# Gate products of a recurrent layer in rounded passes, and a shorter low-rank product in a gated linear attention layer

**Trace summary.** How to read it: one execution, slowest core, us unless ns; L and a number is a source line. 1 busy time by engine, 2 the same in 40 slices (tenths; PEclk the granted TensorE clock), 3 DMA queues, 4 the chain that set the end, 5 groups by cost and what they waited for, 6 DMA issues and landing times.

```text
span 1758.1 us, 20741 instructions
## 1 busy us (share of the span) xinstructions
PE 1742.9 (99%) x8017; PEld 1431.7 (81%) x8017; DVE 1082.4 (62%) x1536; ACT 776.2 (44%) x1216; POOL 866.1 (49%) x375
## 2 busy tenths in 40 slices
PE   9999999999999999999999999999999999999998
PEld 8888778888888888888888888877877888888787
DVE  4794543776356589944565357487867960358843
ACT  5524435343234344554342234455545542455542
POOL 4343223577446669934466446544544544334321
PEclk9999999999999999999999999999999999999999
DMA  6232112344334423222344333533332333242111
GB/s 208 76 95 90 61 41 80 99 129 156 96 97 132 147 81 103 78 64 92 96 132 150 99 99 120 156 110 95 96 96 84 96 96 101 77 116 76 57 60 48
DMA packets 113154, 175.11 MB, mean 100 GB/s; under 512 B 12864, under 2 KB 39104, under 8 KB 113056
## 3 DMA queue, kind: packets, MB, share of 16 engines
q1 hardware_dynamic: 113056, 173.79, 32.3%
HBM read 170.09 MB, written 2.10 MB: 98 GB/s over the span
## 4 chain that ended last, share of the span: by engine, by line
PE 90%; DVE 7%; ACT 2%; issue 1%; DMA 0%; DVEq 0%; SPq 0%; ACTq 0%
PE bank L713 27%; PE bank L715 27%; PE bank L714 27%; PE bank L1115 2%; PE bank L1059 1%; DVE bank L2328 1%; PE bank L899 1%; PE bank L917 1%; PE bank L799 1%; DVE conv_toeplitz L462 1%; PE bank L1259 0%; PE bank L1274 0%; DVE gla_g L2671 0%; PE bank L907 0%; DVE gla_middle L2672 0%
## 5 line engine op out<-in xcount | busy, mean ns | idle before, releaser
L2820 POOL TENSOR_TENSOR w_lo<-w_raw,w_hi 128x1024 fp32r<-128x1024 f32 (+1 forms) x310 | 785.6, 2545 | 845.3 <-ACT w_hi L1367 845.0
L1367 ACT ACTIVATE w_hi<-w_raw 128x1024 fp32r<-128x1024 f32 (+1 forms) x310 | 323.4, 1054 | 518.4 <-PE bank L715 408.6
L713 PE MATMUL bank<-x_hi,w_hi 128*128 128x512 f32 (+1 forms) x1264 | 502.2, 397 | 1.0 <-DVE conv_u L2369 0.7
L715 PE MATMUL bank<-x_hi,w_lo 128*128 128x512 f32 (+1 forms) x1264 | 492.5, 390 | 0.0
L714 PE MATMUL bank<-x_lo,w_hi 128*128 128x512 f32 (+1 forms) x1264 | 492.0, 389 | 0.0
L713 PEld LDWEIGHTS bank<-x_hi,w_hi 128*128 128x128 f32 (+1 forms) x1264 | 236.8, 187 | 55.3 <-issue 6.3
L714 PEld LDWEIGHTS bank<-x_lo,w_hi 128*128 128x128 f32 (+1 forms) x1264 | 236.9, 187 | 52.7 <-issue 3.8
L715 PEld LDWEIGHTS bank<-x_hi,w_lo 128*128 128x128 f32 (+1 forms) x1264 | 236.7, 187 | 50.3
L713 PE MATMUL bank<-w_hi,f_hi 128*128 128x512 f32 x480 | 187.6, 391 | 0.1
L715 PE MATMUL bank<-w_hi,f_lo 128*128 128x512 f32 x480 | 186.9, 389 | 0.0
L714 PE MATMUL bank<-w_lo,f_hi 128*128 128x512 f32 x480 | 186.8, 389 | 0.0
(11 more groups left out here) (348 smaller groups left out, 2338.2 us busy)
## 6 DMA issues: line engine op xcount, KB each, us to landing
w_raw<-in_mlp_w SPq DMA_DIRECT2D x144, 512.0 KB, 3.8
w_raw<-in_even_w_in SPq DMA_DIRECT2D x48, 512.0 KB, 3.8
w_raw<-in_dsa_w_in SPq DMA_DIRECT2D x28, 512.0 KB, 3.6
w_raw<-in_odd_w_in SPq DMA_DIRECT2D x24, 512.0 KB, 3.7
w_raw<-in_conv_w_pw SPq DMA_DIRECT2D x32, 256.0 KB, 3.0
w_raw<-in_even_w_out SPq DMA_DIRECT2D x16, 512.0 KB, 3.8
w_raw<-in_dsa_w_out SPq DMA_DIRECT2D x8, 512.0 KB, 3.7
w_raw<-in_mlp_w SPq DMA_DIRECT2D x16, 256.0 KB, 3.1
```

The source lines that it names most:

```text
L713: e.matmul(o, sh, mh, start=first, stop=False)
L715: m = e.matmul(o, sl, mh, start=False, stop=last)
L1367: e.activation(hi, src, ACT.Copy).then_inc(*w_hi.up(u))
L2820: e.tensor_tensor(lo, src, hi.bitcast(F32), ALU.subtract).then_inc(*w_lo.up(u))
```

**Timings so far.**

| | us |
|---|---|
| device time, median of 3 runs (1759.7 to 1760.26) | 1760.24 |
| profiled execution | 1760.25 |
| its span | 1758.1 |
| TensorE busy | 1742.9 (99%) |
| VectorE / ScalarE / GpSimd busy | 1082.4 / 776.2 / 866.1 |
| TensorE's waits after 1100 us, in all | 3.4 |
| of these: for masked scores of VectorE, once | 1.4 |
| of these: for states of VectorE, once | 0.7 |
| ScalarE rounds 1024 columns of weights | 1.05 |

**Computes.**

```python
def rg_lru(u, gate_w, gate_b, lam, reverse):
    ...
    gates = jax.nn.sigmoid(jnp.einsum('bshi,ghij->gbshj', uh, gate_w) + gate_b[:, None, None])
    r, i = gates[0].reshape(...), gates[1].reshape(...)
    log_a = -RG_C * r * jax.nn.softplus(-lam)
    a = jnp.exp(log_a)
    b = jnp.sqrt(-jnp.expm1(2.0 * log_a)) * (i * uf)
    # h[s] = a[s] * h[s-1] + b[s], forwards or backwards
    ...

def even_layer(...):
    h = rmsnorm_2(x, norm_pre)
    xa, za, xb, gb, gc, zb = jnp.split(h @ w_in, [...], axis=-1)
    ua = centred_dwconv(xa, conv_w, RG_CONV_LEFT) + conv_b
    ya = rg_lru(ua, ..., False) + rg_lru(ua, ..., True)
    ya = ya * jax.nn.silu(za)
    yb = gb * centred_dwconv(gc * xb, sc_w, SC_CONV_LEFT) * jax.nn.silu(zb)
    return x + rmsnorm_2(jnp.concatenate([ya, yb], axis=-1) @ w_out, norm_post)

def odd_layer(...):
    q, k, v, r, lr = jnp.split(rmsnorm_2(x, norm_pre) @ w_in, [...], axis=-1)
    z = jnp.einsum('bsdr,drk->dbsk', lr.reshape(bsz, seq, 2, 16), w_gate_lr) + b_gate
    log_alpha = jax.nn.log_sigmoid(z) / 16
    o = gla_chunked(q, k, v, log_alpha[0]) + gla_chunked(reversed, log_alpha[1])   # 4 heads, chunks of 64
    y = (rmsnorm_2(o, head_norm_g) * jax.nn.silu(r)) @ w_out
    return x + rmsnorm_2(y, norm_post)
```

**Modification.** The gate products of (g, d) = (0, 0), (0, 1) and (1, 0) become trios of rounded passes, with high and low parts of the gate weights and of ua made on ScalarE, GpSimd and VectorE; (1, 1) stays as it was. Pairs now hold both gates of one j. The low-rank weights stand in four copies, the fourth replaced by the low part, so that two passes (high and low activations) do the work of three; the z products contract over 128 rows in place of 96. Outputs of head 0 go in another order of tiles, and the decay sums of head 3 go behind the masking of head 1 on VectorE.

```diff
-    add("lr", odd_in, [(3 * D, 2 * GLA_RANK)] * 3, 0, KD, KD)
+    add("lr", odd_in, [(3 * D, 2 * GLA_RANK)] * 4, 0, KD, KD)
...
+FIRST_TILES = [3, 2, 0, 1]
...
 # TensorE
             def gate_products(g, d, pair, banks):
                 for which, j in pair:
-                    b = banks[j]
+                    b, n = banks[2 * (j % 2) + which], 4 * which + j
                     empty(b)
-                    w.wait_ge(*gates_in.at(g, d, 1))
-                    w.wait_ge(*ua_out.at(g, j))
-                    e.matmul(bank[b][:, :], gw[:, 4 * which + j, :], ua[:, j, :], start=True,
-                             stop=True).then_inc(*gate_mm.up(g, d, which, j))
+                    if (g, d) in SPLIT_GATES:
+                        w.wait_ge(*gate_w_lo.at(g, d))
+                        w.wait_ge(*u_lo.at(g, j))
+                        trio(bank[b][:, :], True, True, (GH[:, n, :], GL[:, n, :]), (UH[:, j, :], UL[:, j, :]),
+                             gate_mm.up(g, d, which, j))
+                    else:
...
-            WJ = [(which, j) for which in range(2) for j in range(4)]
+            WJ = [(which, j) for j in range(4) for which in range(2)]
...
-            for k in by_features("lr", X, x5):
-                pass
+            w.wait_ge(*w_lo.at(lr_unit))
+            for k in range(KD):
+                w.wait_ge(*x5(k))
+                e.matmul(bank[0][:, :], lr_w[:, k, :], XH[:, k, :], start=k == 0, stop=False)
+                m = e.matmul(bank[0][:, :], lr_w[:, k, :], XL[:, k, :], start=False, stop=k == KD - 1)
...
                 elif k in (3, 4):
-                    outputs(0, 2 * k - 6)
-                    outputs(0, 2 * k - 5)
+                    for t in FIRST_TILES[2 * k - 6:2 * k - 4]:
+                        outputs(0, t)
...
 # ScalarE
+            def round_gate_w(g, d):
+                w.wait_ge(*gates_in.at(g, d, 1))
+                e.activation(GH[:, :, :], gw[:, :, :], ACT.Copy).then_inc(*gate_hi.up(f"w{g}{d}"))
+
+            def round_u(g, j):
+                w.wait_ge(*ua_out.at(g, j))
+                e.activation(UH[:, j, :], ua[:, j, :], ACT.Copy).then_inc(*gate_hi.up("u", g, j))
...
                 if g == 0:
+                    round_gate_w(0, 0)
                     copy_row(2, LOW[2], rrow)
                     w.wait_ge(*row.at(2))
                     e.activation(rrow2[:, :], rrow[:, :], ACT.Square).then_inc(*row.up(3))
                 for k in stream(f"gc{g}"):
+                    if k in (3, 4):
+                        round_u(g, k - 3)
+                    elif k == 7:
+                        round_u(g, 3)
...
                         gate_sigmoids(g, 0, WJ[2 * k - 10:2 * k - 8], other(BANKS[f"gc{g}"]))
+                        if k == 5:
+                            round_u(g, 2)
...
 # VectorE, in long_conv(g), which stands before make_coef and the taking of gc
                     m.then_inc(*ua_out.up(g, j))
+                    if j:
+                        split_u(g, j - 1)
+                split_u(g, 3)
+
+            def split_u(g, j):
+                w.wait_ge(*gate_hi.at("u", g, j))
+                e.tensor_tensor(UL[:, j, :], ua[:, j, :], UH[:, j, :].bitcast(F32), ALU.subtract).then_inc(*u_lo.up(g, j))
...
-            decay_sums(3, 0)
             intra(1, 0)
             intra(1, 1)
+            decay_sums(3, 0)
...
 # GpSimd
+            def split_gate_w(g, d):
+                w.wait_ge(*gates_in.at(g, d, 1))
+                w.wait_ge(*gate_hi.at(f"w{g}{d}"))
+                e.tensor_tensor(GL[:, :, :], gw[:, :, :], GH[:, :, :].bitcast(F32), ALU.subtract).then_inc(*gate_w_lo.up(g, d))
...
 # SyncE
-            for i in range(3):
+            for i in range(4):
                 for d in range(2):
                     at = i * LR + d * GLA_RANK
                     e.dma_start(stt[at:at + GLA_RANK, d, 0:2, :],
```

More of the change, by code:

```diff
@@ L247 @@
 LAST_TILES = [0, 3, 1, 2]
-Y_ORDER = [0, 2, 1, 3, 4, 5, 6, 7]
+FIRST_TILES = [3, 2, 0, 1]
 HEAD_TILES = [(h, t) for h in range(GLA_HEADS - 1) for t in range(T)] + [(GLA_HEADS - 1, t) for t in LAST_TILES]
+PRODUCT_TILES = [(0, t) for t in FIRST_TILES] + HEAD_TILES[T:]
 def chunk_order(d):
@@ L343, in build @@
             YBL = sb("yb_lo", [P, KD, S], F32R, scope=scope)
+            with ExitStack() as gate_scope:
+                sb("place_of_first_y", [P, 4, S], scope=gate_scope)
+                GH = sb("gate_w_hi", [P, 8, P], F32R, scope=gate_scope)
+                GL = sb("gate_w_lo", [P, 8, P], F32R, scope=gate_scope)
             ya = sb("rg_y", [P, KD, S], scope=scope)
+            UH, UL = YBH[:, 4:8, :], YBL[:, 4:8, :]
             ua = sb("rg_u", [P, 4, S], scope=scope)
@@ L384, in build @@
         LR = 2 * GLA_RANK
-        lrT = kst[0][0:3 * LR, :, :].rearrange("p t n -> p (t n)")
-        wg = stt[0:3 * LR, :, 0:2, :]
-        lr3, wg3 = lr_stack[0:3 * LR, :], wg_stack[0:3 * LR, :, :, :]
+        lrT = kst[0][0:4 * LR, :, :].rearrange("p t n -> p (t n)")
+        wg = stt[0:4 * LR, :, 0:2, :]
+        lr4, wg4 = lr_stack[0:4 * LR, :], wg_stack[0:4 * LR, :, :, :]
         z_tmp = [e1[0][0], e1[0][1]]
@@ L487, in build @@
         gates_in = signal("gate_w_landed", [(g, d, which) for g in range(2) for d in range(2) for which in range(2)], 16)
-        wg_in = signal("wg_landed", range(6), 16)
+        wg_in = signal("wg_landed", range(8), 16)
         head_in = signal("head_gain_landed", ["row"], 16)
@@ L603, in build @@
         ua_out = signal("rg_u_made", GJ)
[L604 to L607, removed]
+        GATES = [(g, d, which, j) for g in range(2) for d in range(2) for j in range(4) for which in range(2)]
+        SPLIT_GATES = [(0, 0), (0, 1), (1, 0)]
+        gate_mm = signal("gate_product", GATES)
+        gate_sig = signal("gate_sigmoid", GATES)
+        gate_hi = signal("gate_operands_rounded", ["w00"] + [("u", 0, j) for j in range(4)] + ["w01", "w10"] +
+                         [("u", 1, j) for j in range(4)])
+        gate_w_lo = signal("gate_w_split", SPLIT_GATES)
+        u_lo = signal("rg_u_split", GJ)
         tanh_out = signal("decay_tanh", GDJ)
@@ L648, in y_bank @@
         def y_bank(k):
-            return HIGH[k] if k < 4 else HIGH[(k + 1) % 4]
+            return HIGH[(0, 2, 1, 3)[k]] if k < 4 else HIGH[(k + 1) % 4]
         LAST_TURN = [(slice(0, (T - 1) * P), BANKS["gq"][0]), (slice((T - 1) * P, S), BANKS["eout1"][1])]
@@ L687, in build @@
         st_out = signal("state_made", [(h, d, n + 1) for h, d in HEAD_DIRS for n in range(NCH - 1)])
-        o_mm = signal("head_product", HEAD_TILES)
+        o_mm = signal("head_product", PRODUCT_TILES)
         o_sq = signal("head_squared", HEAD_TILES)
@@ L691, in build @@
         y_out = signal("head_scaled", HEAD_TILES)
-        y_turned = signal("y_turned", Y_ORDER)
-        y_hi = signal("y_hi_rounded", Y_ORDER)
-        y_lo = signal("y_lo_split", Y_ORDER)
+        y_turned = signal("y_turned", range(KD))
+        y_hi = signal("y_hi_rounded", range(KD))
+        y_lo = signal("y_lo_split", range(KD))
         own_act, own_dve = Own(ctx.enter_context(nc.semaphore("act_own"))), Own(ctx.enter_context(nc.semaphore("dve_own")))
@@ L1110, in gate_products @@
                 for which, j in pair:
-                    b = banks[j]
+                    b, n = banks[2 * (j % 2) + which], 4 * which + j
                     empty(b)
-                    w.wait_ge(*gates_in.at(g, d, 1))
-                    w.wait_ge(*ua_out.at(g, j))
-                    e.matmul(bank[b][:, :], gw[:, 4 * which + j, :], ua[:, j, :], start=True,
-                             stop=True).then_inc(*gate_mm.up(g, d, which, j))
+                    if (g, d) in SPLIT_GATES:
[6 more added lines that the diff above has]
+                        w.wait_ge(*ua_out.at(g, j))
+                        e.matmul(bank[b][:, :], gw[:, n, :], ua[:, j, :], start=True,
+                                 stop=True).then_inc(*gate_mm.up(g, d, which, j))
                     free[b] = gate_sig.at(g, d, which, j)
-            WJ = [(which, j) for which in range(2) for j in range(4)]
+            WJ = [(which, j) for j in range(4) for which in range(2)]
             def x4(k):
@@ L1206, in tensor_program @@
                 free[HIGH[j]] = q_gla.at(j)
-            for k in by_features("lr", X, x5):
-                pass
+            lr_unit = UNITS["lr"][0]
+            lr_w = by_rows(lr_unit, ring(lr_unit)[1])
+            empty(0)
+            w.wait_ge(*w_lo.at(lr_unit))
[3 more added lines that the diff above has]
+                m = e.matmul(bank[0][:, :], lr_w[:, k, :], XL[:, k, :], start=False, stop=k == KD - 1)
+            m.then_inc(*used.up(lr_unit))
             free[0] = lr_out.at("lr")
@@ L1214, in z_product @@
                 w.wait_ge(*lr_out.at("lr_lo"))
-                wz = wg3[:, d, h // 2, (h % 2) * P:(h % 2 + 1) * P]
-                e.matmul(bank[b][:, :], wz, lr3, start=True, stop=True).then_inc(*z_mm.up(h, d))
```

(41 more changed lines are left out.)

**Predicted.** TensorE, busy for 99% of the span, was taken as the bound unless another engine makes it wait. VectorE's 7.9 us delay less savings of 3.6, 1.2 and 1.4 gave +1.7 us: 1762 us, range 1756 to 1767.

**After the run.** Run time went up by 0.64%.

The changed kernel takes 1770.86 us (median of 6 runs, 1770.74 to 1773.69), the kernel before 1759.98 us in the same rounds: 1.0064 times as long, 95% interval 1.0053 to 1.0074. That is 10.9 us slower. The forecast was 1762 us with a range up to 1767 us. The profiled execution took 1771.4 us, its span 1769.6 us.

What follows compares the result with a forecast made beforehand.

Steps and rivals of the forecast that it cites:

- the savings: TensorE: twelve gate pairs save 0.40 us each, 4.8 us; low-rank product 1.8, odd-layer order 1.4; 8 us by TensorE alone.
- The odd layer was put at about -2.6 us: Odd layer: low-rank product saves 1.8 less perhaps 0.6 us for weight loads; new order removes 1.4 us wait for masked scores.
- the first delay: Even layer, group 0: ScalarE rounds gate weights before copying the norm row, so VectorE's convolution starts some 7.2 us later.
- the 4 us that the prediction saw: Even layer, first gate pair at 1174.57: TensorE waits some 4 us, hidden in the same delay as VectorE's.
- VectorE's work in front of gc: Even layer: four splits of about 0.6 us, 2.5 us in all, before the coefficients; VectorE reaches gc 7.9 us later.
- the clock: TensorE: its clock may fall in gaps of several microseconds, making the kernel clearly slower, about 1768 us.
- one of two ways to about 1768 us: Slower case: TensorE's clock falls in the gaps, or later VectorE work makes gb wait too; 0.37 chance for slower.

Runs made afterwards that it cites:

- The kernel with two gaps left: Changed kernel with the norm row copied before the first gate-weight rounding and GpSimd's group 1 gate-weight split moved behind xa's weights: 1761.36 us, ratio 1.0010.

**Why the prediction was wrong.**

**The main cause.** The change makes TensorE's work shorter, and the kernel is slower by 10.9 us (1759.98 to 1770.86 us), because rounding and splitting of the gate operands was put in front of work that TensorE waits for, on engines that work in the order of their program. TensorE stood idle in three places of the even layer, for 6.3, 4.7 and 3.5 us, and ran at half clock for ten passes behind each of the first two, 2.2 us each time. The loss went as this was taken away step by step: with ScalarE copying the norm row before it rounds the first gate weights, 1766.63 us; with GpSimd also splitting the weights of the next product before the gate weights of group 1, 1761.36; with VectorE's coefficients also left out in front of the taking of gc, 1755.10. With the first gate set left as single products instead, and GpSimd's order mended, the kernel took 1752.98 us, 6.8 us faster than before the change.

**What was right: the savings.** The prediction priced a pair of gate products at 1.76 us before and 1.36 us in passes. The trace has 1.36 us, and two runs that differ by eight such pairs differ by 3.2 us, 0.40 us a pair. The odd layer was put at about -2.6 us (low-rank product and waits); alone it measured -3.6 us.

**What was right: the first delay.** The prediction said that ScalarE, waiting for the gate weights, would hold up the row of reciprocal norms, and VectorE's convolution would start some 7.2 us later. It started 6.7 us later, at 1168.61 us. TensorE's own delay was larger than the 4 us that the prediction saw: the row stood in one of gc's banks, so TensorE stopped for 6.3 us, and the first pair started 8.6 us later. As the prediction said, this was hidden behind VectorE's delay: TensorE still waited 4.7 us for VectorE before the fourth pair.

**The step that failed: VectorE's work in front of gc.** The prediction added 2.5 us for four splits of 0.6 us and let TensorE be 7.9 us late at the fourth pair. It was 12.3 us late (1202.99 in place of 1190.73). The four splits took 0.68, 2.88, 0.69 and 2.54 us, the long ones while GpSimd split weights, and before the last VectorE waited 3.1 us for ScalarE, which rounds u between its sigmoids. That is 6.8 + 3.1 = 9.9 us in place of 2.5; against it the twelve taps took 13.0 us where they had taken 14.47. The prediction's price for a split was one that holds only with GpSimd idle, and it had no wait for ScalarE. The kernel before shows the same effect: three weight splits of GpSimd fell among its twelve taps, which took 1.21 us each on average, where six taps beside an idle GpSimd, in the run with the norm row copied first, took 0.76 us each. That the coefficients in this row of work set TensorE's wait was tested: when VectorE left them out, the wait of 3.5 us that was then left before the fourth pair went, and the kernel took 6.3 us less.

**The step that was left out: GpSimd's order.** Nothing in the prediction priced the third gap. GpSimd waited 16.78 us for ScalarE to round the gate weights of group 1, with weight blocks behind it that TensorE needed; TensorE then waited 3.5 us. Moving this one split behind the blocks saved 5.3 us, with what the clock had lost.

**The step that was taken for a side case: the clock.** The prediction named a falling clock as one of two ways to about 1768 us, and put it at nothing in its sum. The clock did fall, to 0.67 and 0.56 on average in the stretches behind the two long gaps, worth 4.4 us of TensorE's time. Part of the first loss is hidden, because VectorE's lateness set the start of the fourth pair whatever TensorE lost before.

**How the miss adds up.** The forecast was +1.7 us and the measured change +10.9, 9.2 us more. The fourth pair was 12.3 us late in place of 7.9, which is 4.4; passes at half clock behind it cost 2.2; the third gap cost 3.5; and the odd layer saved 1.0 more than forecast. Together that is 9.1 us.

**What the first gap was worth.** The norm row's lateness explains only part. With that order alone mended the kernel gained 4.2 us, not the 9 that were expected of it: GpSimd still waited 8.47 us for the gate weights, then ran three weight splits without a pause in the middle of VectorE's taps, and three taps took 8.45 us instead of 2.3. That put a new wait of 2.9 us before the second pair.

What stays open: no run took GpSimd's work alone out of the stretch of the taps, so that VectorE was slowed by it rests on the traces of several kernels, not on a run of its own. Of the odd layer's 3.6 us, 1.8 are the eight passes at 0.227 us and about 1.2 the waits of TensorE (3.4 us before, 2.2 after); the rest is not accounted for.

**What to carry to other kernels.**

When TensorE is busy all the time, a cheaper form of a product is worth its saving only if the preparation of its operands fits into idle time of the other engines: find, for each engine that does it, what stands behind it in its program and how much time that has to spare (here 1.8 us on VectorE before gc). Never put a step that waits for a load or for a late engine in front of a short step that others wait for. Where there is no room, as with the first gate set here, leave that part in the costlier form: 16 of the 24 products in passes gave 1752.98 us, where all 24 gave 1770.86 us, and 1761.36 with ScalarE and GpSimd in the better order.

**What the runs showed of the hardware.**

- In these traces an operation of VectorE with two inputs in SBUF that began beside a weight split of GpSimd ended only after that split, by about 0.55 us for the subtractions. Taps of 128x512 took 0.76 us each with GpSimd idle and 2.8 us each while GpSimd split weights without a pause; a subtraction of the same size took 0.68 us or 2.5 to 2.9 us. The Trainium skill, in "SBUF — State Buffer", section "Who interferes with whom", says that a VectorE instruction with two SBUF inputs contends with a GpSimd instruction that reads SBUF. The traces here agree, with 0.76 against 2.8 us. In the kernel before, an operation with one input was held as well: a TENSOR_SCALAR of 128x16, elsewhere 0.17 us, took 2.29 us when it began 0.10 us behind a split (VectorE, then GpSimd):

```profile
1182.84 2.29 DVE L2443 TENSOR_SCALAR sp_s<-sp_s 128x16 f32<-128x16 f32 x1
...
1182.74 2.37 POOL L2820 TENSOR_TENSOR w_lo<-w_raw,w_hi 128x1024 fp32r<-128x1024 f32 x1 [6.78 <-ACT w_hi L1367]
```

- A gap of TensorE costs more than its length where the clock falls in it. After a busy stretch and a gap of 6.3 us, ten passes ran at the level of 1.2 GHz, 0.427 us instead of 0.227 us each. Shorter gaps did it in one run and not in another: behind the same gap of 3.5 us the clock stayed at 1.00 in the profile of the changed kernel and fell to 0.79 on average over 8 us in that of the kernel with the norm row copied first. In the profiles of the changed kernel and of its three variants with gaps left in the even layer, passes at half clock followed all three gaps of 4.7 and 6.3 us, and two of the six gaps of 2.6 to 3.5 us. The kernel with two gaps left, of 3.5 and 2.6 us, spread over 1759.15 to 1764.12 us; the kernel before, without them, over 1759.26 to 1760.70 us. That the clock makes this spread is likely, but no run shows it.
